# Halving the u stage's last two k steps around q's first pairs of weight units

## The edit

The last two k steps (14 and 15) are worked one half of the channels after the other. Between the halves stand q's first two pairs of units and the sums of squares. GpSimd's two clears and ScalarE's evictions wait accordingly: what lies over the buffers of k = 14 waits for all eight tiles.

```diff
-ORDER = ["q0:0-1", "q0:1-4", "u_turn", "kv", ...
+ORDER = ["q0:0-2", "q0:2-4", "u_turn", "kv", ...
@@ gpsimd
-            pool.wait_ge(k_done, KT - 1)
             for h in range(2):
+                if h == 0:
+                    pool.wait_ge(k_done, KT - 2)
+                else:
+                    pool.wait_ge(tile_done, len(TILES))
                 v.memset(u_past[h][0:TOK, 0, :], 0.0).then_inc(zeroed, 1)
@@ scalar, tiles 2 to 7
-                act.wait_ge(tile_done, i + 1)
+                act.wait_ge(tile_done, len(TILES) if n else i + 1)
@@ tensor
-            for k in range(KT):
+            for k in range(KT - 2):
                 ...                                   # all 8 tiles: hi*hi, then hi*lo, then lo*hi; k_done
-                else:                                 # k = 15
-                    for i in range(len(TILES)):
-                        u_part(i, k, True, True)
-                        pe.wait_ge(wlo_ready, k + 1)
-                        u_part(i, k, True, False)
-                        pe.wait_ge(xlo_ready, k + 1)
-                        u_part(i, k, False, True, stop=True).then_inc(tile_done, 1)
-                        if i == 3:
-                            pe.wait_ge(xg_ready, KT)
-                            stream("q0", 0, 1)
-                            ...                       # sums of squares
+            for n in range(2):
+                half = [i for i, (_, m) in enumerate(TILES) if m == n]
+                for k in (KT - 2, KT - 1):
+                    pe.wait_ge(xhi_ready, k + 1)
+                    pe.wait_ge(whi_ready, k + 2)
+                    for i in half:
+                        u_part(i, k, True, True)
+                    pe.wait_ge(wlo_ready, k + 1)
+                    for i in half:
+                        u_part(i, k, True, False)
+                    pe.wait_ge(xlo_ready, k + 1)
+                    for i in half:
+                        ins = u_part(i, k, False, True, stop=k == KT - 1)
+                        if k == KT - 1:
+                            ins.then_inc(tile_done, 1)
+                if n == 0:
+                    pe.wait_ge(xg_ready, KT)
+                    stream("q0", 0, 2)
+                    ...                               # the same sums of squares
```

More of the change, by code:

```diff
@@ L64 @@
 FFN = DFF // NB
-ORDER = ["q0:0-1", "q0:1-4", "u_turn", "kv", "tab0", "g0:0-1", "turn q0", "past0", "tab1", "g0:1-2", "past1", "tab2", "g0:2-3", "past2", "tab3",
+ORDER = ["q0:0-2", "q0:2-4", "u_turn", "kv", "tab0", "g0:0-1", "turn q0", "past0", "tab1", "g0:1-2", "past1", "tab2", "g0:2-3", "past2", "tab3",
          "g0:3-4", "past3", "b_turn", "power1", "g1:0-1", "turn g0", "bu0", "bu1", "g1:1-2", "bu2", "bu3",
@@ L987, in _ @@
                 mm(u_bank[0][:, 0:P], ones[:, :], ones[:, :], start=True, stop=True)
-            for k in range(KT):
+            for k in range(KT - 2):
                 pe.wait_ge(xhi_ready, k + 1)
                 pe.wait_ge(whi_ready, k + (2 if k else 1))
-                if k < KT - 1:
-                    for i in range(len(TILES)):
-                        if k == 0 and i == 4:
-                            pe.wait_ge(whi_ready, 2)
-                        u_part(i, k, True, True, start=k == 0)
+                for i in range(len(TILES)):
+                    if k == 0 and i == 4:
+                        pe.wait_ge(whi_ready, 2)
+                    u_part(i, k, True, True, start=k == 0)
+                pe.wait_ge(wlo_ready, k + 1)
+                for i in range(len(TILES)):
+                    u_part(i, k, True, False)
+                pe.wait_ge(xlo_ready, k + 1)
+                for i in range(len(TILES)):
+                    ins = u_part(i, k, False, True)
+                ins.then_inc(k_done, 1)
@@ L1000, in _ @@
                     pe.wait_ge(xlo_ready, k + 1)
-                    for i in range(len(TILES)):
-                        ins = u_part(i, k, False, True)
-                    ins.then_inc(k_done, 1)
-                else:
-                    for i in range(len(TILES)):
-                        u_part(i, k, True, True)
-                        pe.wait_ge(wlo_ready, k + 1)
-                        u_part(i, k, True, False)
-                        pe.wait_ge(xlo_ready, k + 1)
-                        u_part(i, k, False, True, stop=True).then_inc(tile_done, 1)
-                        if i == 3:
-                            pe.wait_ge(xg_ready, KT)
-                            stream("q0", 0, 1)
[L1016 to L1028, removed]
@@ new lines, in _ @@
+                    for i in half:
[5 more added lines that the diff above has]
+                    stream("q0", 0, 2)
+                    pe.wait_ge(ones_ready, 1)
+                    pe.wait_ge(sqk_added, KT - 1)
+                    out_ = take(3, var_ready, 1)
+                    own_sq, prev_sq = sq_all[:, 0:TOK], sq_all[:, T - TOK:]
+                    for e, part in enumerate((prev_sq, own_sq)):
+                        rows = slice(64 * e, 64 * e + 64)
+                        mm(out_[:, rows], ones[:, :], part, start=True, stop=True)
+                        mm(out_[rows, P + 4:P + 5], part, ones[:, 0:1], start=True, stop=True)
+                        mm(out_[rows, P + 5:P + 6], own_sq, ones[:, 0:1], start=True, stop=True)
+                    for j in range(QT):
+                        ins = mm(out_[:, P + j:P + j + 1], sq_all[:, P * j:P * j + P], ones[:, 0:1],
+                                 start=True, stop=True)
+                    ins.then_inc(ssq_done, 1)
```

## The computation

```
h = rms_norm(x, norm1_g);  proj = h @ w_in            # u 1024 | q 1024 | k 128 | v 128 | gates 2 x 2048
y_a = s5_mixer(u, ...)                                # 64 groups of a complex state-space scan, then GLU
y_b = sink_window_attention(q, k, v, sinks)           # 128 keys a chunk of 64
x = x + (sigmoid(ga) * (y_a @ w_a) + sigmoid(gb) * (y_b @ w_b)) @ w_o
h2 = rms_norm(x, norm2_g)
x = x + (silu(h2 @ w_gate) * (h2 @ w_up)) @ w_down    # hidden width 5632
return rms_norm(x, normf_g)
```

## Where the time went without the edit

| | us |
|---|---|
| median of 2 runs | 727.91 |
| the profiled execution, its time | 730.22 |
| its span, slowest core (core 0) | 728.4 |
| spans of the other seven cores | 718.2 to 724.0 |
| PE busy | 588.1 (81%) |
| DVE busy | 200.3 (28%) |
| ACT busy | 107.5 (15%) |
| data moved by DMA | 236.62 MB, mean 325 GB/s |
| chain that ended last | DMA 51%, PE 33%, DVE 13% |

### One profiled run, no edit

The page is one execution under the profiler, slowest core; times in us unless marked ns, Lnnn a source line. Parts: engine busy times, 40 slices in busy tenths (PEclk is TensorE's granted clock), DMA queues, the critical chain, the costliest instruction groups (busy, mean ns, idle before and its releaser), DMA issues.

```text
span 728.4 us, 7287 instructions; the slowest of 8 cores (718.2 to 728.4 us)
## 1 busy us (share of the span) xinstructions
PE 588.1 (81%) x2999; PEld 266.4 (37%) x2999; DVE 200.3 (28%) x417; ACT 107.5 (15%) x194; POOL 22.3 (3%) x35
## 2 busy tenths in 40 slices
PE   8999999999969288999977776667585786667765
PEld 7888857534434122332322222222221222222222
DVE  4987411599999711010000000000000000000002
ACT  5554441242121000010100000000000000001000
POOL 0000003032010000000000000000000000000000
PEclk9999999999989788888887889899979789988998
DMA  7999999999999999999999999999999999799992
GB/s 216 281 304 337 345 319 308 343 341 344 339 334 342 344 329 337 346 345 346 330 342 340 345 342 334 342 343 345 343 326 345 345 345 343 265 310 346 344 336 86
DMA packets 44752, 236.62 MB, mean 325 GB/s; under 512 B 6416, under 2 KB 15760, under 8 KB 17968
## 3 DMA queue, kind: packets, MB, share of 16 engines
q1 hardware_dynamic: 43648, 233.85, 94.9%
q10 hardware_dynamic: 864, 1.72, 0.8%
q0 software_dynamic: 208, 0.59, 0.4%
HBM read 235.56 MB, written 0.52 MB: 324 GB/s over the span
## 4 chain that ended last, share of the span: by engine, by line
DMA 51%; PE 33%; DVE 13%; issue 1%; ACT 1%; SPq 0%; DVEq 0%; ACTq 0%
DMA ring<-w_U 29%; DMA ring<-w_d 20%; PE acc L981 17%; PE side L960 6%; DVE tmp L148 3%; PE turn L960 3%; PE acc L960 3%; DVE own L149 2%; DVE own L151 2%; DMA bias<-bias_p 2%; DVE power L333 1%; DVE b_tmp L334 1%; DMA w_raw<-w_u 1%; PE side L1126 1%; PE turn L1201 1%
## 5 line engine op out<-in xcount | busy, mean ns | idle before, releaser
L981 PE MATMUL acc<-ring,xg 128*64 128x512 f32 x1024 | 261.0, 660 | 64.8 <-DMA ring<-w_U 64.4
L981 PEld LDWEIGHTS acc<-ring,xg 128*64 128x64 f32 x1024 | 82.3, 149 | 224.0 <-issue 222.8
L981 PE MATMUL acc<-ring,m_t 128*64 128x512 f32 x352 | 90.9, 665 | 37.1 <-DMA ring<-w_d 35.6
L928 DVE SCALAR_TENSOR_TENSOR s_c<-s_b,turn 128x256 f32<-128x256 f32 x11 | 4.6, 421 | 235.1 <-ACT s_b L639 235.1
L981 PEld LDWEIGHTS acc<-ring,m_t 128*64 128x64 f32 x352 | 30.3, 152 | 95.9 <-issue 94.2
L981 PE MATMUL acc<-ring,mrg 128*64 128x512 f32 x128 | 34.1, 700 | 1.5 <-DVE mrg L918 1.5
L543 ACT ACTIVATE g_sb<-acc,col 128x512 f32<-128x512 f32 x11 | 7.6, 687 | 170.3 <-PE acc L981 168.7
L690 DVE TENSOR_TENSOR w_low<-w_raw,wk_hi 128x1024 fp32r<-128x1024 f32 x16 | 19.6, 1225 | 18.1 <-ACT wk_hi L493 16.0
L543 ACT ACTIVATE g_sb<-acc 128x512 f32<-128x512 f32 x8 | 4.8, 595 | 130.9 <-PE acc L981 130.9
L960 PE MATMUL side<-wk_hi,xk_hi 128*128 128x512 f32 x64 | 20.2, 392 | 0.7 <-ACT wk_hi L489 0.6
L960 PE MATMUL side<-w_low,xk_hi 128*128 128x512 f32 x64 | 20.1, 391 | 0.1
(11 more groups left out here) (218 smaller groups left out, 535.7 us busy)
## 6 DMA issues: line engine op xcount, KB each, us to landing
ring<-w_G SPq DMA_DIRECT2D x44, 1024.0 KB, 33.3
ring<-w_U SPq DMA_DIRECT2D x44, 1024.0 KB, 34.1
ring<-w_d SPq DMA_DIRECT2D x42, 1024.0 KB, 12.7
ring<-w_g SPq DMA_DIRECT2D x32, 1024.0 KB, 14.4
ring<-w_o SPq DMA_DIRECT2D x16, 1024.0 KB, 22.9
ring<-w_q SPq DMA_DIRECT2D x8, 1024.0 KB, 20.6
ring<-w_b SPq DMA_DIRECT2D x8, 1024.0 KB, 16.8
ring<-w_a SPq DMA_DIRECT2D x8, 1024.0 KB, 18.9
```

The lines of the kernel that those rows point to most:

```text
L981: ins = mm(acc[nb % 2][rows, :], still[job[0]][:, k, :], k_tiles(ring[PLACE[u]], NB)[:, j, :], start=k == 0, stop=k == kt - 1)
```

## Measured

Change in run time: +0.3%.

| | before | changed |
|---|---|---|
| median, us | 727.76 (36 runs) | 730.42 (37 runs) |
| ratio | 1 | 1.003, 95% interval 1.0021 to 1.0039 |
| the profiled execution, us | 730.22 | 729.82 |
| mean span of its eight cores, us | 722.6 | 725.9 |
| PE busy, slowest core, us | 588.1 | 601.0 |

The kernel became about 0.3% slower, 2.2 to 2.7 us, where 726.0 us had been forecast. The slowest cores of the two profiled executions, 728.4 and 728.0 us, hide that; the means of the eight cores show it, so most of what follows reads several cores. What an average of eight cores says is worked out from the windows or timelines of each core. A ratio and its interval leave out the runs in which one half of the cores ran clearly longer at a lower clock, while the medians count all runs, so the two need not agree.

The account below looks back on a forecast made before the run. From about 344 us on, DMA loads of the ring were taken to bound the kernel, at about 340 GB/s; the 1.9 us DMA lead gave 727.9 - 1.9 = 726.0 us, 8 times in 10 between 723.9 and 728.5.

Parts of the forecast that it names:

- the first hole: DMA short of work between 104 and 114 us, lacking 0.65 MB; the gap at 106 to 114 should close.
- The lead: DMA runs about 1.9 us ahead once four units are issued by 98 us instead of two, and keeps it.
- TensorE's price: At q's start between the halves, TensorE pays some 0.7 us for the wait on the bank.
- The strongest way to the other side: From 112 to 344 us, TensorE's 0.7 us delay frees every later slot later, the lead is used up: 728.6 us.

Follow-up runs that it names:

- the three other kernels tried on that chip: Changed kernel with only one pair between the halves, 734.32 us; kernel before with two pairs, no halves, 733.34; changed kernel, squares ahead of q, 733.19.
- the lateness without the pair: Kernel before with the last four small sums of squares done twice, making TensorE about 1.0 us later: 731.65 us, ratio 1.0029 (0.9992 to 1.0065).
- the pair without the lateness: Changed kernel with one of three products left out for k = 14 (8 matmuls): 736.12 us, ratio 1.0027 (0.9982 to 1.0073).

## Review

### Why the prediction was wrong

**The main cause.** The change does not take away the DMA engines' idle time, it moves it: weights come as 1 MB loads into a ring of slots, and a load can start only when TensorE has freed a slot. In the kernel before the ring of weight loads ran short of free slots at 104 to 112 us and was full again at 150 to 190 us. Freeing two more units at 98 us filled the first hole on seven of eight cores and opened one at 160 to 168 us: averaged over the eight cores, idle DMA time went from 1.3 to 0.5 us in 100 to 124 us and from 0.2 to 1.4 us in 150 to 190 us; on a second chip from 1.1 to 0.2 and from 0.2 to 0.9. A lead of 0.6 MB at 150 us was a lag of 0.2 MB at 180 us: more was given back than had been won. TensorE was through with the feed-forward's second block, for which it waits for loads, 2.0 us later (2.2 on the second chip), and the kernel is 0.3% slower (ratio 1.0021 to 1.0039). That the hole moved and the lead was lost is shown; how the second hole and TensorE's lateness share the 0.3% is not.

**The step that failed** is "The DMA then runs about 1.9 us ahead and keeps it, since it is saturated nearly throughout afterwards". A share near 1.0 says that the queue did not run empty, not how near it was. An estimate from the rows of before: the loads behind the pair that ends at 160 us wait for that pair's slots, and by then about 51 MB are issued in all (36 units of 1.05 MB, and 13 MB of x, the u stage's weights and parameters), while 49.8 MB had been fetched at 160 us in the mean of the cores. That is 1.2 MB, about 3.5 us at 340 GB/s, of reserve. A lead of 0.6 MB halves it, and the way from a freed slot to the first byte has to fit into the rest; how long that way is was not measured, but the changed kernel's queue did run short there (a share of 0.69 and 0.67 in two windows of core 2). The stage afterwards frees slots at TensorE's pace, which the change does not quicken.

**What of it held.** The forecast that the first hole would close was right in the mean: 0 to 0.7 us of idle time are left in the kernels that stream two pairs there. On core 0 of the changed kernel, where the clock fell, 2.4 us stayed. The lead was put at 1.9 us; 0.6 MB by 150 us is 1.6 us at 340 GB/s, so its size was nearly right and only its keeping was wrong. TensorE's price was put at 0.7 us, the wait for q's bank, and left out of the sum, which lets DMA alone set the end; the wait measured 0.65 us on core 0, but the transposition of q's first block came 1.2 us later in the mean (1.4 on the second chip). The rest is the granted clock: on three of eight cores it was 0.57 to 0.59 in 100 to 104 us after q's 7 us and the small sums, and those three reached the transposition of u 2.0 to 2.4 us later than before, the others 0.2 to 0.9. The strongest way to the other side had been told with its mechanism, the lead "used up waiting for slots" while TensorE is late, and with 728.6 us; and the time did go that way, to 730.4, beyond the range's upper end of 728.5. The lead was used up as told there. That TensorE's delay lasted at every later slot is not shown: the feed-forward's first block was transposed 1.2 us earlier than before in the mean, and 2.5 us later on the second chip.

**What tells it from its rivals.** That the halves of the channels move the hole is out: two pairs in the old place, without the halves, move it just as well (idle 0.6 and 1.9 us) and win nothing (ratio 1.0013, interval 0.9994 to 1.0032). Whether the halves also cost time is open: with them and one pair only, the ratio was 1.0012 (0.9988 to 1.0036). That only a late TensorE opens the second hole is out too: with one product of k = 14 left out, six cores were at the transposition of q's first block at 124.4 us, ahead of the kernel before (124.9), and still had 0.8 us of idle time at 150 to 190 us against 0.2. A late TensorE goes with a wider one: the other two cores, 3.4 us late and at a granted clock of 0.81, had 7.2 us. The wait for q's bank does not show as the cost: with the sums of squares in that gap the ratio was 1.0016 (0.9996 to 1.0035), though the clock fell there as well. And the place at 155 to 165 us does matter to the end: with eight small steps of TensorE (the products of B and u) moved behind the next pair of units, so that its slots came 1.9 us earlier, the changed kernel took 729.80 us against 732.54 before (0.9950 to 0.9987), and TensorE was through with the feed-forward's second block 4 us earlier than in the three other kernels tried on that chip. In the median of a run's eight cores that is 725.1 us against 727.1 for the kernel before, while the same move without the change, on another chip, gave 725.9 against 726.1. So the steps' new place seems to pay only together with the early pair, and the change seems to need it; the two were not run side by side, and for the slowest core the move alone gave 0.9956 with an interval up to 1.0002.

**What stays open.** The idle time of DMA does not add up to the end. It came to 1.5 us before and 1.9 changed (the two stretches), but the feed-forward's second block was ready 2.0 us later; the kernel with the small steps moved had 2.7 us of it and was the fastest. Part of the gap may be uneven DMA engines. Near 630 us the sync engine issues nothing until a certain load has landed; when it landed, the cores had fetched 210.0 MB in the kernel before (on both chips) and 210.4 in the changed one, 209.0 with the small steps moved. The same progress thus cost 0.4 MB, 1.2 us, more, spent on units further back, and afterwards DMA is idle with loads still in flight, as core 2 shows, kernel before

```profile
626.00:634.00 8.00, 4.78 (x22) 1.84 (x24) 0.00 (x0) 0.00 (x0) 0.00 (x0) 1.00 0.91 320
```

and changed kernel:

```profile
626.00:634.00 8.00, 3.65 (x16) 1.26 (x16) 0.00 (x0) 0.00 (x0) 0.00 (x0) 1.00 0.72 240
```

The Trainium skill, page "DMA: Bandwidth & Descriptors", section "Why a DMA increments its semaphore by 16 and not by 1", says that a transfer runs on up to 16 engines that finish independently and that only the full count means it has landed. The rows agree so far as a share of 0.72 with loads in flight goes; no row here names the engines. How the second hole would make that spread larger was not tested. Nor is it settled how the 0.3% is shared between the lateness of TensorE and the early pair: the lateness without the pair gave 1.0029 (0.9992 to 1.0065), the pair without the lateness 1.0027 (0.9982 to 1.0073), the latter with two cores some 8 us behind the rest in three of its eight runs. In the median of the eight cores both are above the kernel before, by 2.8 and 2.0 us.

### What to carry to other kernels

Before a hole in a saturated DMA queue is filled by freeing buffers earlier, find the next place where the ring is short: reckon issued minus fetched bytes at each release. The smallest reserve should bound how much lead can be carried; the estimate here agrees with that, and no run tested it by itself. A utilisation of 1.0 is no reserve. And read all cores: in the changed kernel one core kept a hole of 2.4 us where the mean was 0.5, in another kernel two cores at a clock of 0.81 made most of an average of eight, and the slowest cores of two profiled runs stood in the reverse order of the medians.

### What the hardware showed that was not expected

- After the queue had run short, the rate stayed low for ten microseconds although the share was full again: 301 against 340 GB/s at a share of 0.99 on core 2 (170 to 180 us), 301 to 322 against 331 to 343 over the eight cores.
- TensorE's granted clock fell after q's stream and the one-column sums although TensorE had hardly been idle: 0.57 in 100 to 104 us on core 0. It is not the change's own: the second trace of the kernel before shows 0.88 in 90 to 104 us on two of eight cores, the first on none. Moving or doubling the small sums did not remove it; with 8 matmuls of k = 14 left out no core had it in 90 to 104 us, though two had a clock of 0.81 from 112 us on.
- Fewer idle microseconds of DMA did not mean an earlier landing: on one chip the feed-forward's second block was ready at 366.4 us with 2.7 us of idle time (small steps moved), and at 370.5 to 371.1 us with 2.4 to 3.5 (the other variants).
